# Expert loop of a mixture-of-experts layer: another order of the casts, the transposes and the three product passes

## What was changed

- ScalarE takes the gate's SiLU of the first half ahead of the cast of piece 4, which moves from the end of the previous expert to the first chunk of its own; the cast of the next x rows comes after both halves, the affine part (`h_part`) ahead of them.
- The transposes of the first hidden half and those of the next chunk's rows both come ahead of the product of piece 3.
- Products go pass by pass: all high by high of a piece, then low x by high w, then high x by low w. Each pass waits only for its own operands. The down products do the same over both columns.
- The low part of piece 0 moves from GpSimd to VectorE. The low parts of pieces 0 and 1 of the next expert stand ahead of VectorE's copy of the result, that of piece 2 behind it, and that of piece 3 in the first chunk of its own expert.

The diff, without the lines that only rename the semaphore `lo_pool` to `lo_first`:

```diff
@@ -685,12 +685,7 @@
                     gather(1)
                     pool.wait_ge(y_filled, (SLOTS - SEQ * TOPK // P) // NT * 16)
 
-                    def first_lo(e):
-                        pool.wait_ge(hi_first, e + 1)
-                        nc.gpsimd.tensor_tensor(wlo[:, 0], raw[:, 0], whi[:, 0].bitcast(f32), ALU.subtract).then_inc(lo_pool, 1)
-
                     def body(e, j, first, ahead):
-                        ahead(lambda: first_lo(e + 1))
                         pool.wait_ge(y_act, j + 2)
                         pool.wait_ge(y_dve, j + 2)
                         pool.sem_inc(rows_seen, 1)
@@ -710,15 +705,32 @@
                             last = nc.tensor.transpose(ps[:, k // 4, (k % 4) * P:(k % 4 + 1) * P], xg[:, k * P:(k + 1) * P], ident)
                         last.then_inc(turned, 1)
 
-                    def hidden(j, e, q, done, ks=range(KD)):
-
-                        if ks[0] == 0:
-                            wait_lo(pe, e, q)
-                        for k in ks:
-                            w = slice(k * FH, (k + 1) * FH)
-                            last = three_passes(ps[:, q, 0:FH], xhi[:, k], xlo[:, k], whi[:, q, w], wlo[:, q, w], k == 0, k == KD - 1)
-                        if ks[-1] == KD - 1:
-                            last.then_inc(done, 1)
+                    def wait_hi(e, q):
+
+                        if q == 0:
+                            pe.wait_ge(hi_first, e + 1)
+                        elif q == 5:
+                            pe.wait_ge(hi_last, e + 1)
+                        else:
+                            pe.wait_ge(hi_done, e * 4 + q)
+
+                    def hidden_highs(e, q):
+
+                        wait_hi(e, q)
+                        for k in range(KD):
+                            nc.tensor.matmul(ps[:, q, 0:FH], xhi[:, k], whi[:, q, k * FH:(k + 1) * FH], start=(k == 0), stop=False)
+
+                    def hidden_low_x(q):
+
+                        for k in range(KD):
+                            nc.tensor.matmul(ps[:, q, 0:FH], xlo[:, k], whi[:, q, k * FH:(k + 1) * FH], start=False, stop=False)
+
+                    def hidden_low_w(e, q, done):
+
+                        wait_lo(pe, e, q)
+                        for k in range(KD):
+                            last = nc.tensor.matmul(ps[:, q, 0:FH], xhi[:, k], wlo[:, q, k * FH:(k + 1) * FH], start=False, stop=(k == KD - 1))
+                        last.then_inc(done, 1)
 
                     def transpose_hidden(j, h):
                         pe.wait_ge(a_ready, j * 2 + h + 1)
@@ -726,36 +738,48 @@
                             last = nc.tensor.transpose(ps[:, 4 + h, f * P:(f + 1) * P], a_[:, h, f * P:(f + 1) * P], ident)
                         last.then_inc(ta[h], 1)
 
-                    def down(e, h, col):
-
-                        for f in range(2):
-                            w = slice(f * D + col * HALF, f * D + (col + 1) * HALF)
-                            last = three_passes(ps[:, 6 + col], ahi[:, 2 * h + f], alo[:, 2 * h + f], whi[:, 4 + h, w], wlo[:, 4 + h, w],
-                                         h == 0 and f == 0, h == 1 and f == 1)
+                    def down(h, a, w, first=False, end=False):
+
+                        for col in range(2):
+                            for f in range(2):
+                                n_ = slice(f * D + col * HALF, f * D + (col + 1) * HALF)
+                                last = nc.tensor.matmul(ps[:, 6 + col], a[:, 2 * h + f], w[:, 4 + h, n_], start=(first and f == 0), stop=(end and f == 1))
                         return last
 
                     transpose_rows(0)
 
                     def body(e, j, first, ahead):
+                        pe.wait_ge(xhi_ready, j + 1)
+                        hidden_highs(e, 0)
                         pe.wait_ge(xlo_ready, j + 1)
-                        hidden(j, e, 0, gd[0])
-                        hidden(j, e, 1, ud[0])
-                        hidden(j, e, 2, gd[1])
-                        hidden(j, e, 3, ud[1], range(KD // 2))
+                        hidden_low_x(0)
+                        hidden_low_w(e, 0, gd[0])
+                        for q, done in ((1, ud[0]), (2, gd[1])):
+                            hidden_highs(e, q)
+                            hidden_low_x(q)
+                            hidden_low_w(e, q, done)
                         transpose_hidden(j, 0)
-                        hidden(j, e, 3, ud[1], range(KD // 2, KD))
-                        pe.wait_ge(alo_ready, j * 2 + 1)
-                        wait_lo(pe, e, 4)
+                        transpose_rows(j + 1)
+                        hidden_highs(e, 3)
+                        hidden_low_x(3)
+                        hidden_low_w(e, 3, ud[1])
+                        pe.wait_ge(ahi_ready, j * 2 + 1)
+                        wait_hi(e, 4)
                         pe.wait_ge(y_act, j + 1)
                         pe.wait_ge(y_dve, j + 1)
-                        down(e, 0, 0)
+                        down(0, ahi, whi, first=True)
+                        pe.wait_ge(alo_ready, j * 2 + 1)
+                        down(0, alo, whi)
                         transpose_hidden(j, 1)
-                        transpose_rows(j + 1)
-                        down(e, 0, 1)
+                        wait_lo(pe, e, 4)
+                        down(0, ahi, wlo)
+                        pe.wait_ge(ahi_ready, j * 2 + 2)
+                        wait_hi(e, 5)
+                        down(1, ahi, whi)
                         pe.wait_ge(alo_ready, j * 2 + 2)
+                        down(1, alo, whi)
                         wait_lo(pe, e, 5)
-                        down(e, 1, 0)
-                        down(e, 1, 1).then_inc(d_done, 1)
+                        down(1, ahi, wlo, end=True).then_inc(d_done, 1)
 
                     chunks(pe, body)
 
@@ -796,22 +820,22 @@
                     act.sem_inc(y_free, 1)
                     h_part(0)
                     x_hi(0)
-                    split_hi(0, 4, None)
 
                     def body(e, j, first, ahead):
                         silu(j, 0)
+                        first(lambda: split_hi(e, 4, None))
+                        a_hi(j, 0)
                         silu(j, 1)
+                        h_part(j + 1)
                         ahead(lambda: split_hi(e + 1, 0, j + 1))
-                        a_hi(j, 0)
                         first(lambda: split_hi(e, 5, None))
                         a_hi(j, 1)
-                        h_part(j + 1)
                         x_hi(j + 1)
                         ahead(lambda: split_hi(e + 1, 1, j + 1))
                         act.wait_ge(d_done, j + 1)
                         act.wait_ge(y_free, j + 1)
                         nc.scalar.copy(ysb[:, 0:HALF], ps[:, 6]).then_inc(y_act, 1)
-                        ahead(lambda: [split_hi(e + 1, q, j + 1) for q in (2, 3, 4)])
+                        ahead(lambda: [split_hi(e + 1, q, j + 1) for q in (2, 3)])
 
                     chunks(act, body)
 
@@ -845,26 +869,30 @@
                         f = "p f n -> p (f n)"
                         nc.vector.tensor_tensor(alo[:, 2 * h:2 * h + 2].rearrange(f), ps[:, 4 + h, 0:2 * P], ahi[:, 2 * h:2 * h + 2].rearrange(f).bitcast(f32), ALU.subtract).then_inc(alo_ready, 1)
 
+                    def first_lo(e):
+                        dve.wait_ge(hi_first, e + 1)
+                        nc.vector.tensor_tensor(wlo[:, 0], raw[:, 0], whi[:, 0].bitcast(f32), ALU.subtract).then_inc(lo_first, 1)
+
                     dve.sem_inc(y_dve, 1)
                     split_lo(0, 1)
                     split_lo(0, 2)
                     h_part(0)
                     x_lo(0)
-                    split_lo(0, 3)
 
                     def body(e, j, first, ahead):
                         gated(j, 0)
-                        first(lambda: split_lo(e, 4))
+                        first(lambda: [split_lo(e, 3), split_lo(e, 4)])
                         a_lo(j, 0)
                         gated(j, 1)
+                        h_part(j + 1)
+                        a_lo(j, 1)
                         first(lambda: split_lo(e, 5))
-                        a_lo(j, 1)
-                        h_part(j + 1)
                         x_lo(j + 1)
+                        ahead(lambda: [first_lo(e + 1), split_lo(e + 1, 1)])
                         dve.wait_ge(d_done, j + 1)
                         dve.wait_ge(y_free, j + 1)
                         nc.vector.tensor_copy(ysb[:, HALF:D], ps[:, 7]).then_inc(y_dve, 1)
-                        ahead(lambda: [split_lo(e + 1, q) for q in (1, 2, 3)])
+                        ahead(lambda: split_lo(e + 1, 2))
 
                     chunks(dve, body)
```

(6 more changed lines are left out.)

## The program it belongs to

```
def expert_block(args):
    xc, e = args
    return (jax.nn.silu(xc @ w_gate[e]) * (xc @ w_up[e])) @ w_down[e]
ys = lax.map(expert_block, (xs, chunk_e))
```

## The kernel as it stood

| | |
|---|---|
| Median of 3 executions | 3119.3 us (3117.07 to 3121.64) |
| Profiled execution, its own time | 3121.95 us |
| Profiled execution, span of the trace | 3120.3 us |
| TensorE matmul busy, whole span | 2535.2 us (81%) |
| VectorE / ScalarE / GpSimd busy | 57% / 37% / 30% |
| From 870 to 1340 us (expert loop of the first layer): result copies of VectorE, one for each chunk | 22 |
| Same stretch: casts of weight pieces on ScalarE that waited for the load | 62.8 us, 21 times |
| 860 to 1345 us: TensorE waiting for hidden_low, for the gated product, for x_low | 34.0, 9.2, 4.9 us |
| 2500 to 3065 us, with routing: the same three | 38.4, 10.4, 9.7 us |
| Granted TensorE clock, 860 to 1345 us | 0.99 |
| DMA share and rate, 860 to 1100 us | 0.66, 245 GB/s |
| Gather of a chunk's rows, issue to landing, all 51 | 4.0 / 9.0 / 10.6 us (min / median / max) |

### Its profile

The page is one execution under the profiler, slowest core; times in us unless marked ns, Lnnn a source line. Parts: engine busy times, 40 slices in busy tenths (PEclk is TensorE's granted clock), DMA queues, the critical chain, the costliest instruction groups (busy, mean ns, idle before and its releaser), DMA issues. The chain is left out here.

```text
span 3120.3 us, 39719 instructions
## 1 busy us (share of the span) xinstructions
PE 2535.2 (81%) x13702; PEld 2037.7 (65%) x13703; DVE 1786.3 (57%) x1935; ACT 1148.3 (37%) x1532; POOL 940.0 (30%) x736
## 2 busy tenths in 40 slices
PE   2599838889489889946899999998998959988872
PEld 1479725658378788835776676685685549887762
DVE  6488765536575666563337437437436553557676
ACT  0421133341354555543223223224123433555663
POOL 0132049964032222230025107107105101232333
PEclk8799969999699999975898998999998879999996
DMA  9411003351475676551222222313203143558776
GB/s 396 154 41 42 13 31 105 122 182 34 165 274 207 245 266 249 208 216 56 70 85 78 88 85 84 81 51 120 86 28 121 48 170 134 212 192 308 268 288 224
DMA packets 121385, 454.46 MB, mean 146 GB/s; under 512 B 11824, under 2 KB 45104, under 8 KB 93648
## 3 DMA queue, kind: packets, MB, share of 16 engines
q1 hardware_dynamic: 102416, 376.73, 33.8%
q0 software_dynamic: 18880, 76.55, 6.8%
HBM read 395.96 MB, written 65.67 MB: 148 GB/s over the span
## 5 line engine op out<-in xcount | busy, mean ns | idle before, releaser
L195 PE MATMUL ps<-w_low,x_high 128*128 128x256 f32 x1504 | 436.5, 290 | 19.4 <-DVE x_low L836 18.7
L196 PE MATMUL ps<-w_high,x_low 128*128 128x256 f32 x1504 | 426.4, 283 | 0.0
L197 PE MATMUL ps<-w_high,x_high 128*128 128x256 f32 x1504 | 426.2, 283 | 0.0
L826 DVE TENSOR_TENSOR w_low<-w_raw,w_high 128x2048 fp32r<-128x2048 f32 x160 | 408.3, 2578 | 26.5 <-ACT w_high L772 25.1
L772 ACT CAST w_high<-w_raw 128x2048 fp32r<-128x2048 f32 x184 | 347.9, 1907 | 126.3 <-DMA w_raw<-in_experts 125.3
L2088 POOL TENSOR_SCALAR work<-work,small 128x256 f32<-128x256 f32 x128 | 162.9, 1273 | 578.4 <-DMA work<-acs_rows 332.4
L195 PEld LDWEIGHTS ps<-w_low,x_high 128*128 128x128 f32 x1504 | 289.2, 192 | 37.6 <-issue 33.0
L196 PEld LDWEIGHTS ps<-w_high,x_low 128*128 128x128 f32 x1504 | 289.4, 192 | 0.3
L197 PEld LDWEIGHTS ps<-w_high,x_high 128*128 128x128 f32 x1504 | 289.0, 192 | 0.0
L195 PE MATMUL ps<-ssm_h_low,piece_high 128*128 128x512 f32 x640 | 255.4, 399 | 20.0 <-DVE piece_low L2195 20.0
L196 PE MATMUL ps<-ssm_h_high,piece_low 128*128 128x512 f32 x640 | 252.0, 394 | 0.0
(11 more groups left out here) (408 smaller groups left out, 5593.7 us busy)
## 6 DMA issues: line engine op xcount, KB each, us to landing
w_raw<-in_experts SPq DMA_DIRECT2D x192, 1024.0 KB, 6.3
work<-in_ada_w SPq DMA_DIRECT2D x6, 4096.0 KB, 18.7
work<-in_ada_w SPq DMA_DIRECT2D x96, 256.0 KB, 2.8
yrows<-work POOLq DMA_DIRECT2D x47, 512.0 KB, 3.0
work<-acs_rows SPq DMA_DIRECT2D x32, 512.0 KB, 7.8
work<-in_ssm_xbc SPq DMA_DIRECT2D x24, 512.0 KB, 3.4
work<-x_parked SPq DMA_DIRECT2D x24, 512.0 KB, 3.3
x_parked<-work SPq DMA_DIRECT2D x24, 512.0 KB, 2.6
```

What stands on the lines that cost most here:

```text
L195: nc.tensor.matmul(out_, lh, rl, start=start, stop=False)
L196: nc.tensor.matmul(out_, ll, rh, start=False, stop=False)
L197: return nc.tensor.matmul(out_, lh, rh, start=False, stop=stop)
L826: nc.vector.tensor_tensor(wlo[:, q], raw[:, slot[q]], whi[:, q].bitcast(f32), ALU.subtract).then_inc(lo_done, 1)
```

## Measured

Run time went up by 6.6%.

The changed kernel took 3322.9 us (median of four executions, 3321.8 to 3326.8), the kernel before 3118.9 us beside it. The ratio is 1.0658, with a 95% interval of 1.0641 to 1.0675: 204 us slower.

The account below looks back on a forecast made before the run. TensorE was taken to bound the expert loops: first chunks 2.0 us longer, 30 times, cost 60 us, and chunks within an expert give back 6 us, so 54 us more, 3173 us, with a range of 3108 to 3225 us.

Parts of the forecast that it names:

- nearly all waits for hidden_low, the gated product and x_low would go: TensorE, expert loops: later low parts, earlier SiLU and x_low let nearly all of 107 us of waits go.
- the need for the rows and their gather move towards each other: Next chunk's rows: needed 9.1 us into a chunk instead of some 14, while their gather starts behind VectorE's later result copy.
- The end of VectorE's copy: VectorE's result copy, behind low parts of pieces 0 and 1: ends 6.1 or 3.9 us into the next chunk, not 0.7.
- The gather's issue: Gather of the next chunk's rows: issued 2.4 us behind the end of VectorE's result copy.
- The landing: Gather among weight loads: takes 9.8 us, perhaps 8 with GpSimd less disturbed; rows at 16.5 or 14.3 us.
- The work left behind the landing: TensorE in a first chunk, once the gathered rows are there: work of 10.2 us left.
- the length of a first chunk: First chunk of an expert: 24.5 to 26.7 us summed, 24.3 us taken, 2.0 us more, 30 times, 60 us.
- shorter landings: Gathers in first chunks: quicker landing gives back part of the 24.5 to 26.7 us, so 24.3 us was taken.
- Chunks within an expert: Chunks after an expert's first, whose rows land in time (4.3 us): give back some 0.4 us each, 6 us in all.
- VectorE's additional work as such: Follow-up forecasts' rival: VectorE's extra low part per expert, with weight loads, keeps first chunks long whatever the order; no chance given.

## Looking back

### Why the prediction was right in direction and wrong in size

The main cause: in the first chunk of each expert TensorE waits for the gather of the next chunk's rows. The change needs those rows some 9 to 12 us into such a chunk instead of about 15, and they land at 17.5 us on average instead of 13.1, since the gather stands behind VectorE's copy of the result and that copy behind two weight subtractions. TensorE's idle time there grew by 228.1 us, from 21.6 to 249.7, in a kernel that became 204 us slower. With the copy alone moved back ahead of the subtractions the wait fell by 131.0 us and the kernel took 3195.3 us, 127.6 us less. With the row transposes moved back (and hidden_high and hidden_low of the second half ahead of the next rows' affine part, as late transposes require) the wait fell from 249.7 to 50.9 us and it took 3158.4 us, 1.33% above before instead of 6.58%. In the changed kernel TensorE nowhere waits for hidden_high, so it is unlikely that the reordering in the latter run gained by itself; this was not run alone. The kernel before with its row transposes moved ahead, and nothing else, waited 72.9 us for the gather and took 3160.6 us, 38 us more.

It is not the only cause. With copy and transposes both moved back TensorE waited 22.0 us for the gather, where 21.6 us had been before the change, and the kernel still took 3192.7 us, 75 us above before. The load of piece 4 then landed 12.7 us into a first chunk on average, against 8.3 us before and 10.9 us in the changed kernel, and TensorE waited 52.3 us for hidden_high, whose cast stands behind that of piece 4.

The forecast was 3173 us, 54 us slower, in a range of 3108 to 3225 us. The time was 3322.9 us.

The mechanism was forecast; its size was not. Step by step:

- That nearly all waits for hidden_low, the gated product and x_low would go: right. They were 106.6 us; none of them is left; new are 11.7 us for w_low and 22.4 us of issue.
- That the need for the rows and their gather move towards each other, and so lose more than that: right, and the reason for the slower time.
- The end of VectorE's copy, forecast at 6.1 us into the next chunk behind an expert of one chunk, and 3.9 us otherwise: in the trace of the changed kernel 4.9 us in the chunk shown, behind an expert of one chunk, and 3.9 us behind the next expert, which has two. In the former VectorE finished hidden_low 3.6 us before the chunk's end, where 2.6 was taken.
- The gather's issue, forecast 2.4 us behind the copy: too small. It came 3.9 us behind, and the rows of before already showed 3.1 us, from the copy's end at 1071.2 to 1074.25 us.
- The landing: 9.8 us was read from before, and then "perhaps 8" was taken, with GpSimd less disturbed. It was 9.9 us in the chunk shown and 9.5 us on average, and GpSimd was not less disturbed: its gather instruction took 2.51 us beside VectorE's subtractions, against 0.99 us in a chunk without them. The rows came at 18.7 us, not 16.5.
- The work left behind the landing, forecast 10.2 us: 12.2 us. It was taken from a chunk without a wait, at the upper clock; that the wait itself would lower the clock was put at nothing. During an 8.4 us wait the granted clock was 0.62 and behind it 0.50, and the transposes and first products ran at 1.2 GHz. In one first chunk with a wait of 1.9 us (copy moved back) the same work took 10.4 us at the upper level. The Trainium skill, page "TensorE: Matmul & The Clock Gate", section "HAM oscillation — how this bites in real kernels", describes such a loop, in which a wait for DMA lets the clock fall and the next stretch starts cold; this trace agrees, with 0.62 in the wait and 0.50 in the 4 us behind it.
- The step that failed is the length of a first chunk. The forecast summed 24.5 to 26.7 us with the three terms above too small (in the chunk shown by 1.5 us for the issue, 1.9 for the landing and 2.0 for the work behind it, less 1.2 for the copy), and then took 24.3 us, below its own sum, for "shorter landings" that no row showed. The thirteen first chunks among 19 successive ones of the first layer took 30.5 us on average, by ScalarE's copies (506.0 us in all, less six of 18.3 us); before, 22.5 us (409.1 us, less 116.7 us for the same six). That is 8.0 us more for each, where 2.0 was forecast.
- Chunks within an expert, forecast to give back 0.4 us each: they gave some 1.1 us (116.7 us for six before, 109.8 after).

The whole adds up, as far as modelled ends of matmuls allow. TensorE's waits in the expert loops are now 249.7 us for the gather, 27.9 us ahead of a piece's first products (22.4 of issue, 5.5 for x_high) and 11.7 us for w_low, 289.3 us together. Before they were 21.6 us for the gather, 72.4 for hidden_low, 19.6 for the gated product and 18.7 for x_low, 132.3 us together. That is 157.0 us more. Matmul busy time is 43.0 us more with as many matmuls (2578.2 against 2535.2), and the granted clock from 860 to 1345 us was 0.87, against 0.99: 200.0 us in all, against 200.8 us between the spans.

Among rivals, VectorE's additional work as such is not the main cause: it has 190 weight subtractions after, 434.0 us, against 160 of 408.3 us before, and with all of them kept and the transposes late the kernel took 3158.4 us. But the low part of piece 0, moved from GpSimd to VectorE, is one of the two subtractions ahead of the copy, and it stands ahead of the low part of piece 1, for which the load of piece 4 waits. What this move costs was not measured by itself. With the transposes late and the copy late, 41 us are left; they are spread over short waits (hidden_low 28.7 us, w_low 31.6, hidden_high 16.0, issue 22.0, the gather 29.9) in place of the old ones, and 20 us more of matmul busy time (2555.5 us). With both moved back, 75 us are left. How these fall to the pass order, the order of the casts and the low part of piece 0 stays open.

### What to carry to other kernels

When a consumer is moved earlier, follow its input back to the transfer, at the landing time with the other transfers in flight, and count what stands ahead of the issue on each engine of that chain; here a 0.7 us copy put behind two subtractions cost 128 us, and row transposes moved ahead cost the kernel before 38 us by themselves. A wait long enough to drop the granted clock is paid again in what follows it. And undo one move in all engines' lists together: moving the transposes on TensorE alone, with ScalarE's order left, replaced one wait by another (158.4 us for hidden_high), and the copy position that was best with early transposes was 34 us worse with late ones.

### What was not expected of the hardware

- The gather of 512 KB took 9.9 us with weight loads in flight and 4.3 us without; in the wait for it the DMA engines were 0.98 busy at 392 GB/s. It is issued by GpSimd and the loads by SyncE. The Trainium skill, page "DMA: Bandwidth & Descriptors", section "Issuing engines are not separate DMA queues", says that DMAs of different issuers run on the same 16 engines and interleave; the trace agrees.
- GpSimd's copy of a 128x1 index took 1.75 us beside a subtraction of VectorE (it ended at 1071.35 us, the subtraction at 1071.31), and 0.21 us in the next chunk without one. In the kernel before, the subtraction itself took 4.29 us beside GpSimd's own, which ended at 1087.95 us, and 2.28 us alone. The lines are from the kernel after, then from the kernel before:

```profile
1069.02 2.29 DVE L850 TENSOR_TENSOR w_low<-w_raw,w_high 128x2048 fp32r<-128x2048 f32 x1 [0.72 <-ACT w_high L796]
1069.60 1.75 POOL L677 COPY small<-small 128x1 uint32 x1
...
1096.35 0.21 POOL L677 COPY small<-small 128x1 uint32 x1
```

```profile
1082.98 4.97 POOL L690 TENSOR_TENSOR w_low<-w_raw,w_high 128x2048 fp32r<-128x2048 f32 x1 [6.53 <-ACT w_high L772]
1085.81 4.29 DVE L826 TENSOR_TENSOR w_low<-w_raw,w_high 128x2048 fp32r<-128x2048 f32 x1 [1.65 <-ACT w_high L772]
```

The Trainium skill, page "SBUF — State Buffer", section "SBUF: two separate sides", tells of an exclusive pair of ports for which the two engines compete when VectorE has two operands in SBUF and GpSimd reads SBUF too; both pairs of numbers agree with that.
